# First modulation in four quarters, K and Q of the first head group projected together, and GpSimd on the remainders

## What was changed

- The first modulation is computed in four quarters. Each takes 512 columns of shift and 512 of scale together (16 steps of 1,024 elements as before, 64 in all), and gives four blocks of h. The 32 MB of `w_ada` come as 64 DMAs of 512 KB, with rows of 2 KB where they had 4 KB. All of x is requested ahead of them.
- After each quarter TensorE projects its four blocks of h into K (PSUM banks 0 to 3) and Q (banks 4 to 7) together, pieces of K and Q alternating. Bank 7 also takes the sums of the modulation, so ScalarE moves that bank's part of Q out after each of the first three quarters and VectorE adds the parts up later.
- The forget gate's 48 matmuls, which ran beside K, run in the V chunk; the norms, transposes and the gate's log and sum all move into the V chunk.
- The remainders of the 16 blocks of h and of the first 16 weight pieces (K and Q) are taken by GpSimd; VectorE took the 16 of h and all the weight pieces.
- Eight of the 16 accumulation steps over later columns of `w_ada` that ran beside the first group's Q and V move to the two retention stages.

```diff
--- before.py
+++ after.py
@@ -63,8 +63,11 @@
 N_OUT = D // COLS
 
 ADA = 1024
-ADA0_GROUPS = 2 * D // ADA
+ADA0_COLS = 512
+ADA0_GROUPS = D // ADA0_COLS
+ADA0_K = ADA0_COLS // P
 ADA0_RING = 4
+SUM_COLS = 2 * ADA0_K
...
@@ -433,11 +439,11 @@
 
         def first_chunk(g):
 
-            return WC if g == 0 else 0
+            return 2 * WC if g == 0 else 0
 
         pieces, group_at = {}, {}
         next_piece = 0
-        for stage, (c0, c1, count) in enumerate(((WC, 18, KT), (0, 18, 2 * KT), (0, 30, 40), (0, 28, 40))):
+        for stage, (c0, c1, count) in enumerate(((16, 21, 8), (0, 18, 32), (0, 30, 44), (0, 28, 44))):
...
                     sp.dma_start(ada_raw[:, j % 2, :],
                                  w_ada[:, j % KT, 2 * D + ADA * (j // KT):2 * D + ADA * (j // KT + 1)]).then_inc(ada_in[j % 2], 16)
 
+            def load_first(c):
+
+                hold(sp, w_split, c + 1)
+                k = 2 * (c // 2)
+                sp.dma_start(w_raw[:, c % WRING, :].rearrange("p (k n) -> p k n", k=2),
+                             w_in[:, k:k + 2, FOX_COL[c % 2]:FOX_COL[c % 2] + COLS]).then_inc(w_in_sem[c % WRING], 16)
+
+            for t in range(TT):
+                sp.dma_start(x_st[:, t, :], x_rows[t]).then_inc(x_in[t], 16)
+            first_after = {(0, 4): (0, 1), (0, 6): (2, 3), (1, 1): (4,), (1, 2): (5,), (1, 5): (6,), (1, 6): (7,)}
+            for g in (2, 3):
+                first_after.update({(g, 0): (4 * g,), (g, 2): (4 * g + 1,), (g, 5): (4 * g + 2,), (g, 7): (4 * g + 3,)})
             for g in range(ADA0_GROUPS):
-                m, a = g // 2, g % 2
                 for n in range(KT // 2):
 
                     hold(sp, ada0_used, KT * g + 2 * n + 2)
-                    sp.dma_start(ada0_raw[:, n % ADA0_RING, :].rearrange("p (k n) -> p k n", k=2),
-                                 w_ada[:, 2 * n:2 * n + 2, D * a + ADA * m:D * a + ADA * (m + 1)]).then_inc(ada0_in[n % ADA0_RING], 16)
-                    if g == 0 and n < TT:
-                        sp.dma_start(x_st[:, n, :], x_rows[n]).then_inc(x_in[n], 16)
-                    if 8 * a + n in (6, 8, 10, 12):
-                        load_w(w_in, FOX_COL[0], 4 * m + (8 * a + n - 6) // 2, 0)
+                    for a in range(2):
+                        sp.dma_start(ada0_raw[:, n % ADA0_RING, :, a, :],
+                                     w_ada0[:, 2 * n:2 * n + 2, a, ADA0_COLS * g:ADA0_COLS * (g + 1)]).then_inc(ada0_in[n % ADA0_RING], 16)
+                    for c in first_after.get((g, n), ()):
+                        load_first(c)
 
             for g in range(GROUPS):
                 for c in range(first_chunk(g), FOX_W):
                     load_w(w_in, FOX_COL[c // WC] + COLS * g, c, FOX_W * g)
-                    load_ada(g, c)
+                    load_ada(g, c - 2)
             for g in range(GROUPS):
                 for c in range(RET_W):
                     load_w(w_in, RET_COL[c // WC] + COLS * g, c, GROUPS * FOX_W + RET_W * g)
-                    load_ada(GROUPS + g, c)
+                    load_ada(GROUPS + g, c - 2)
+                load_ada(GROUPS + g, RET_W - 2)
...
@@ -627,6 +644,31 @@
                 pool.wait_ge(x_square, t + 1)
                 inverse_root(ssq[:, t:t + 1], rstd[:, t:t + 1], 1, D).then_inc(x_rstd, 1)
 
+            def split_h(k):
+
+                pool.wait_ge(act_rounded, k + 1)
+                pool.tensor_tensor(act_lo[:, k, :], act32[:, k, :], act_hi[:, k, :].bitcast(F32), ALU.subtract).then_inc(act_split, 1)
+
+            def split_w(c):
+
+                pool.wait_ge(w_rounded, c + 1)
+                pool.tensor_tensor(w_lo[:, c % WRING, :], w_raw[:, c % WRING, :], w_hi[:, c % WRING, :].bitcast(F32),
+                                   ALU.subtract).then_inc(w_split, 1)
+
+            split_w(0)
+            split_w(1)
+            for g in range(ADA0_GROUPS):
+                split_h(4 * g)
+                split_h(4 * g + 1)
+                if g == 0:
+                    split_w(2)
+                split_w(4 * g + 3)
+                split_h(4 * g + 2)
+                split_h(4 * g + 3)
+                if g < ADA0_GROUPS - 1:
+                    for c in range(4 * g + 4, 4 * g + 7):
+                        split_w(c)
+
             pool.wait_ge(xt_done, 4 * TT)
             pool.memset(neg_cum[:, :].bitcast(F32), 0.0).then_inc(bias_cleared, 1)
...
-            def modulate(m):
-
-                act.wait_ge(mod0_ready, m + 1)
-                act.wait_ge(xt_out, 4 + 4 * TT)
...
+            def modulate(k):
+
+                if k % ADA0_K == 0:
+                    act.wait_ge(mod0_ready, k // ADA0_K + 1)
+                act.activation(act32[:, k, :], act32[:, k, :], ACT.Identity, scale=mod_cols[:, 16 + k:17 + k],
+                               bias=mod_cols[:, k:k + 1]).then_inc(h_scaled, 1)
+                act.wait_ge(h_scaled, k + 1)
+                act.activation(act_hi[:, k, :], act32[:, k, :], ACT.Copy).then_inc(act_rounded, 1)
...
@@ -817,10 +858,23 @@
                 take_xt(t)
             act.wait_ge(f_in, 16)
             act.activation(f_hi[:, :, :], f_raw[:, :, :], ACT.Copy).then_inc(f_rounded, 1)
-            for m in range(2):
-                for c in range(4 * m, 4 * m + 4):
-                    round_w(c, 0, 0)
-                modulate(m)
+            act.wait_ge(xt_out, 4 + 4 * TT)
+            round_w(0, 0, 0)
+            round_w(1, 0, 0)
+            for g in range(ADA0_GROUPS):
+                modulate(4 * g)
+                modulate(4 * g + 1)
+                if g == 0:
+                    round_w(2, 0, 0)
+                round_w(4 * g + 3, 0, 0)
+                modulate(4 * g + 2)
+                modulate(4 * g + 3)
+                if g < ADA0_GROUPS - 1:
+                    for c in range(4 * g + 4, 4 * g + 7):
+                        round_w(c, 0, 0)
+
+                    act.wait_ge(w_used, WRING + 4 * g + 4)
+                    act.activation(q_parts[:, g, :], psum[:, 7, :], ACT.Copy).then_inc(q_part_out, 1)
 
             def forget_log():
...
@@ -858,21 +912,30 @@
                 z0 = FOX_CHUNKS * g
                     round_w(c, FOX_W * g, FOX_W // WRING * g)
-                    if g == 0 and c == 11:
-                        forget_log()
-                    if g == 0 and c == 13:
-                        forget_round()
-                    if g > 0:
+                    if g == 0:
+                        if c == 17:
+                            take_z(zst, z0)
+                            take_z(v_sb, z0 + 1, TT - 1, TT)
+                        if c == 19:
+                            for h in range(HG):
+                                take_heads(kT, h, h, head_cols[:, 1:2])
+                        if c == 20:
+                            forget_log()
+                            for h in range(HG):
+                                if h == 2:
+                                    forget_round()
+                                take_heads(qT, HG + h, h, head_cols[:, 0:1])
+                    else:
...
-                dve.wait_ge(ada0_sum, 2 + 2 * m + 2)
+                dve.wait_ge(ada0_sum, 2 + m + 1)
+                sh, sc = slice(ADA0_K * m, ADA0_K * (m + 1)), slice(KT + ADA0_K * m, KT + ADA0_K * (m + 1))
+                sums = psum[:, 7, 0:SUM_COLS]
...
-            def split_h(k):
-
-                dve.wait_ge(act_rounded, k + 1)
-                dve.tensor_tensor(act_lo[:, k, :], act32[:, k, :], act_hi[:, k, :].bitcast(F32), ALU.subtract).then_inc(act_split, 1)
...
+            def between(k):
+
+                if k == 7:
+                    take_vectors()
+                if k == 12:
+                    dve.wait_ge(f_rounded, 1)
+                    dve.tensor_tensor(f_lo[:, :, :], f_raw[:, :, :], f_hi[:, :, :].bitcast(F32), ALU.subtract).then_inc(f_split, 1)
+
             for g in range(ADA0_GROUPS):
-                a = g % 2
                 for k in range(KT):
                     n = k // 2
-                    src = ada0_raw[:, n % ADA0_RING, ADA * (k % 2):ADA * (k % 2 + 1)]
+                    src = ada0_raw[:, n % ADA0_RING, k % 2, :, :].rearrange("p a n -> p (a n)")
                     if k % 2 == 0:
-                        dve.wait_ge(ada0_in[n % ADA0_RING], 32 * g + 16 * (n // ADA0_RING + 1))
+                        dve.wait_ge(ada0_in[n % ADA0_RING], 64 * g + 32 * (n // ADA0_RING + 1))
                     if k == 0:
 
                         dve.wait_ge(ada0_sum, g + 1)
-                        dve.tensor_scalar(ada0_acc[:, a, :], src, c_cols[:, 0:1], None, ALU.mult).then_inc(ada0_used, 1)
+                        dve.tensor_scalar(ada0_acc[:, g % 2, :], src, c_cols[:, 0:1], None, ALU.mult).then_inc(ada0_used, 1)
                     else:
 
                         dve.wait_ge(ada0_used, 2 * ADA0_RING + KT * g + k)
-                        dve.scalar_tensor_tensor(ada0_acc[:, a, :], src, c_cols[:, k:k + 1], ada0_acc[:, a, :],
```

(178 more changed lines are left out.)

13 lines of the change are left out of this document (7 added, 6 removed).

## The computation

```python
mod = silu(c) @ w_ada[l] + b_ada[l]               # w_ada is 2048 x 12288: 96 MB
sh1, sc1, g1, sh2, sc2, g2 = jnp.split(mod[:, None, :], 6, axis=-1)
h = rms_norm(x, norm1_w[l]) * (1.0 + sc1) + sh1   # needs the first third of mod
z = h @ w_in[l]                                   # w_in is 2048 x 7176
qa, ka, va, fa, qb, kb, vb, gb = jnp.split(z, splits, axis=-1)
# forgetting attention (8 heads) on qa, ka, va with log_sigmoid(fa + forget_bias)
# retention (8 heads) on qb, kb, vb, gated by gb
x = x + g1 * (concat(o_a, o_b) @ w_out[l])
# then a top-2 mixture of 32 experts on rms_norm(x) modulated by sc2, sh2, times g2
```

## Baseline

| | |
|---|---|
| median of 3 executions | 2196.22 us (2194.11 to 2200.01) |
| the profiled execution | 2194.04 us, its span 2192.4 us |
| TensorE (PE) busy | 1971.3 us, 90% of the span |
| VectorE (DVE) busy | 1211.5 us, 55% |
| ScalarE (ACT) busy | 474.5 us, 22% |
| GpSimd (POOL) busy | 107.3 us, 5% |
| DMA | 630.97 MB, mean 288 GB/s |
| first projection matmul | at 77.3 us of the span |

### Its profile

How to read it: one execution, slowest core, us unless ns; L and a number is a source line. 1 busy time by engine, 2 the same in 40 slices (tenths; PEclk the granted TensorE clock), 3 DMA queues, 4 the chain that set the end, 5 groups by cost and what they waited for, 6 DMA issues and landing times.

```text
span 2192.4 us, 25579 instructions
## 1 busy us (share of the span) xinstructions
PE 1971.3 (90%) x9063; PEld 1172.4 (53%) x9063; DVE 1211.5 (55%) x1313; ACT 474.5 (22%) x704; POOL 107.3 (5%) x164
## 2 busy tenths in 40 slices
PE   2679999999999989899769999999999999999997
PEld 2457787788787778778643333333333333333332
DVE  5957456545665655533554555445545554554555
ACT  5223422232223212522101111111111111111111
POOL 2001000000000000200000000000000000000000
PEclk8789999999999999999879999999999999999998
DMA  9926175345555655734439999999999999999995
GB/s 374 379 103 221 57 254 197 107 144 201 203 183 194 217 175 176 244 100 144 186 107 417 407 414 414 403 402 402 411 403 405 409 411 401 397 411 400 397 412 231
DMA packets 133756, 630.97 MB, mean 288 GB/s; under 512 B 14112, under 2 KB 14216, under 8 KB 80064
## 3 DMA queue, kind: packets, MB, share of 16 engines
q1 hardware_dynamic: 126640, 602.98, 71.5%
q0 software_dynamic: 7056, 27.18, 3.8%
HBM read 628.49 MB, written 11.57 MB: 292 GB/s over the span
## 4 chain that ended last, share of the span: by engine, by line
PE 51%; DMA 35%; DVE 9%; issue 3%; ACT 1%; POOL 1%; SPq 1%; DVEq 0%; POOLq 0%; ACTq 0%
DMA m_raw<-in_w 31%; PE psum L1508 10%; PE psum L1510 10%; PE psum L1509 10%; PE psum L1798 9%; PE psum L1787 3%; DMA ada_raw<-in_w_ada 2%; DVE ada_acc L1081 2%; PE psum L1826 2%; PE psum L1559 1%; PE psum L1695 1%; PE psum L1585 1%; PE psum L1683 1%; DVE ada_acc L1127 1%; DVE h L1339 1%
## 5 line engine op out<-in xcount | busy, mean ns | idle before, releaser
L1798 PE MATMUL psum<-m_raw,xT 128*64 128x512 f32 x1056 | 513.1, 605 | 69.2 <-DMA m_raw<-in_w 59.2
L1799 PE MATMUL psum<-m_raw,xT 128*64 128x512 f32 x1056 | 515.5, 607 | 0.0
L1508 PE MATMUL psum<-w_hi,act_hi 128*128 128x512 f32 x1152 | 467.0, 405 | 28.8 <-DVE act_lo L1059 7.8
L1510 PE MATMUL psum<-w_hi,act_lo 128*128 128x512 f32 x1152 | 454.3, 394 | 0.0
L1509 PE MATMUL psum<-w_lo,act_hi 128*128 128x512 f32 x1152 | 453.8, 394 | 0.0
L1440 DVE TENSOR_TENSOR x<-x,psum 128x1024 f32<-128x1024 f32 x264 | 321.9, 1221 | 203.8 <-PE psum L1787 203.7
L1798 PEld LDWEIGHTS psum<-m_raw,xT 128*64 128x64 f32 x1056 | 122.1, 136 | 322.5 <-issue 320.2
L1064 DVE TENSOR_TENSOR w_lo<-w_raw,w_hi 128x1024 fp32r<-128x1024 f32 x144 | 175.8, 1223 | 212.6 <-ACT w_hi L781 210.7
L1508 PEld LDWEIGHTS psum<-w_hi,act_hi 128*128 128x128 f32 x1152 | 219.3, 190 | 82.4 <-DVE w_lo L1064 9.3
L1510 PEld LDWEIGHTS psum<-w_hi,act_lo 128*128 128x128 f32 x1152 | 219.3, 190 | 48.0
L1509 PEld LDWEIGHTS psum<-w_lo,act_hi 128*128 128x128 f32 x1152 | 219.7, 191 | 43.6
(11 more groups left out here) (264 smaller groups left out, 1469.6 us busy)
## 6 DMA issues: line engine op xcount, KB each, us to landing
m_raw<-in_w SPq DMA_DIRECT2D x396, 1024.0 KB, 23.5
ada_raw<-in_w_ada SPq DMA_DIRECT2D x128, 512.0 KB, 3.9
w_raw<-in_w_in SPq DMA_DIRECT2D x112, 512.0 KB, 4.8
ada_raw<-in_w_ada SPq DMA_DIRECT2D x32, 1024.0 KB, 9.7
w_raw<-in_w_out SPq DMA_DIRECT2D x32, 512.0 KB, 3.8
x_st<-in_x SPq DMA_DIRECT2D x4, 1024.0 KB, 15.8
x<-in_x POOLq DMA_DIRECT2D x4, 1024.0 KB, 14.3
h_dram<-h POOLq DMA_DIRECT2D x4, 1024.0 KB, 7.6
```

The lines of the kernel that those rows point to most:

```text
L1508: mm(psum[:, t, :], act_hi[:, k, tok], wh, start=k == 0, stop=False)
L1510: m = mm(psum[:, t, :], act_lo[:, k, tok], wh, start=False, stop=k == KT - 1)
L1798: mu = mm(psum[0:SLOTS, 4, :], xT[:, k, :], m_raw[c][:, cols], start=k == 0, stop=k == KT - 1)
L1799: mv = mm(psum[SLOTS:P, 4, :], xT[:, k, :], m_raw[c + 1][:, cols], start=k == 0, stop=k == KT - 1)
```

## Measured

Run time went up by 0.78%.

The changed kernel takes 2211.03 us (median of 5 executions, 2209.26 to 2218.62) against 2195.65 us for the kernel before beside it. The ratio is 1.0078, with a 95% interval of 1.0065 to 1.0091: it is slower by 15.4 us. The profiled execution has a span of 2207.0 us against 2192.4. The five executions lie in two groups, 2209 to 2211 and 2217 to 2219 us, and the profiled one is in the faster group, so a position read from a trace belongs to one execution, while the time of a kernel is a median.

The account below looks back on a forecast made before the run. The start was taken as bound by arrival and accumulation of 32 MB; 38 us from fewer remaining matmuls, less about 20 us late start and 4 us crowding in V, gave a 14 us gain: 2182 us, range 2156 to 2199.

Parts of the forecast that it names:

- What is left for TensorE at the last part of the modulation: After 126.71 us, 144 matmuls (33 us) remain before V instead of 312 (71 us), worth 38 us if the start holds.
- How much later the last part starts: Last quarter of the first modulation: about 20 us late, from GpSimd partly holding up VectorE's accumulation.
- GpSimd's own time: Before the last quarter GpSimd splits 15 weight pieces and 12 blocks: 27 us at VectorE's pace, assumed about twice that, 53 us.
- the full case: GpSimd's splitting also holds up VectorE's accumulation: the last one ends near 149 us instead of 120, gain shrinking to 9 us.
- The 2 KB rows of `w_ada`: Loads at the start: rows arriving more slowly, one part of the strongest opposite case, about 2202 us; no separate size.
- The crowded V chunk: First group's V chunk: 4 us lost where norms, transposes and the forget gate crowd into V.
- The sum: Forecast over the first 200 of 2196 us, ending at V: a gain of 14 us, 2182 us.

## Looking back

### Why the prediction was wrong

The kernel became slower by 15.4 us (2211.03 against 2195.65), where a gain of 14 us was forecast. The main cause is the table that spreads the later accumulation steps of the modulation over the chunks. With that table alone the kernel before took 2217.64 us instead of 2195.67, 22 us more. The prediction did not price it at all: it took the change to act on the first 200 us only. A second cause kept the start from gaining what was forecast: the remainders on GpSimd hold up VectorE, which is 10.7 us of the total.

- **What is left for TensorE at the last part of the modulation: right.** It was forecast that 144 instead of 312 matmuls remain, worth 38 us. From the start of the last part to the first attention scores TensorE took 106.5 us before (126.71 to 233.18) and 69.4 us after (158.91 to 228.28), 37.1 us less. About 3 us of this are not due to the fewer matmuls: with the table alone the same stretch took 103.0 us (126.29 to 229.33).
- **How much later the last part starts: mechanism right, size wrong.** 20 us were forecast, on partial holding up between GpSimd and VectorE; it was 32.2 us. GpSimd's own time was guessed well, 53 us. Estimated from the trace it is 51.1 us: 15 remainders of 1,024 elements at the 2.38 us that one took with VectorE idle beside it, and 12 of 512 elements at 1.28 us. The share of it that VectorE pays was set too low. Its accumulations, which read two SBUF operands, went from 1.28 to 1.95 us in the mean, 117.1 us instead of 77.0 for 60, so 40.1 us more. With the remainders back on VectorE they were at 1.283 us again and the last part started 13.5 us earlier, as much as the 40.1 us less the 26.6 us that these remainders take on VectorE (an estimate, at 1.22 and 0.69 us each). The forecast had the full case in it, with the last accumulation ending at 149 us as the bound of a 9 us gain, and weighted it too low; it ended at 153.5 us. The accumulations also began at 18.9 us, where 14 were assumed (8.2 before), as all of x is now requested ahead of them. The Trainium skill, "SBUF — State Buffer", states the rule. By its section "Who interferes with whom", a VectorE instruction with two SBUF inputs contends with a GpSimd instruction that reads SBUF, for a port pair that is held exclusively; by its section "Summary: rules for kernel authors", the one that comes second is blocked until the first is done. The trace agrees: 33 of the 60 accumulations took 1.28 us, 12 took 2.11 to 2.20 and 15 took 3.18 to 3.30, as many as there were remainders of 512 (12) and of 1,024 elements (15) beside them.
- **The cost of GpSimd: 10.7 us of the total.** With the remainders on VectorE and all else as changed, the kernel took 2200.35 us. That is still 4.7 us slower than before, so GpSimd alone does not explain the outcome.
- **The 2 KB rows of `w_ada`: no loss seen.** The prediction named them as a danger. With the remainders on VectorE the stream ran at 385 to 387 GB/s from 77 to 110 us, against 389 GB/s from 40 to 77 us before with 4 KB rows.
- **The crowded V chunk: about as forecast.** 4 us were allowed, and 1.1 us are seen (38.2 us of fewer matmuls less 37.1). Without the 3.4 us that the table alone takes from this stretch it is an estimated 4.5 us.
- **Everything up to the first scores** brought 4.9 us, against the 14 us forecast for the whole kernel. The table alone brings 3.9 us there, so the four quarters with GpSimd on the remainders brought about 1 us. With the remainders on VectorE the scores came 16.7 us earlier than before.
- **The step that failed: what happens after the start.** The sum ended at the V chunk and put the rest at nothing. But eight accumulation steps moved from the first head group to the two retention stages, and with them the ends of the 16-step groups, at each of which VectorE waits for TensorE, moved in every stage; the first retention stage got three ends instead of two. Eight steps are 10 us of work for an engine that is 55% busy, which looks free. It was not. From the first scores to the first expert the changed kernel lost 18.9 us, and the kernel before with only the table lost 20.0. TensorE stood 71.2 instead of 59.4 us there, and it was busy 7.1 us longer, an estimated 4.1 of them because the clock was granted at 0.50 (1.2 GHz) for longer, around the waits. At the longest stall of the kernel with only the table, 7.85 us, a group end held up the next piece of `w_ada`, SyncE requested no weight piece for 15.3 us behind it, and ScalarE and TensorE waited for that piece. At another, 4.50 us, the remainder that TensorE needed stood behind the group end and the four operations of the rotation in VectorE's order.
- **What does not explain it.** The changed order of the loads, alone, made the kernel before 3.0 us faster (2192.65), and undoing it in the changed kernel gave 2216.23 us, nothing back. Taking one more remainder ahead of each group end cut VectorE's standing there from 59.3 to 17.2 us and left the table's cost at 21.9 us, so it is not that standing by itself.
- **The books, by the traces.** The changed kernel: 4.9 us gained up to the first scores, 18.9 lost up to the first expert, 0.6 lost after it, together 14.6 (spans of 2207.0 and 2192.4 us). The kernel before with the table alone: 3.9 gained, 20.0 and 1.9 lost, together 18.0.

What stays open is how the table's 22 us divide between the eight more steps and the place of the group ends. The changed kernel with the old table was not run either. The traces speak for the place. The second head group has 32 steps with either table and lost 9.4 us with the changed one, where its ends fall at other chunks; of the two retention stages, which both got four steps more, the first lost 19.6 us and the second gained 8.9 (of which some is chance in the execution it is held against: the kernel before with only the order of the loads changed gained 5.5 there with 40 steps). Two ends of the first retention stage moved away from the rotation and the norms brought 6 us by the medians, within what the two intervals leave open; the two late stalls were gone and a new one of 5.66 us appeared where the steps now stood denser. Giving the pieces of `w_ada` a queue of their own, so that no weight piece stands behind them, was not tried, and neither was a spread that costs nothing.

### What to carry to other kernels

When a change to one stage also redistributes background work, price it where it lands: read the chunk in which each blocking wait will fall, what stands behind that wait in the same engine's order and in the order in which the loads are requested, and how far ahead of the bound engine they are. A mean busy share of 55% says nothing about that. Time that a helper engine stands is not yet a cost either: here 42 us of it were removed and nothing came back. Before giving work to GpSimd, look at what VectorE runs beside it: if both read two operands from SBUF, add GpSimd's time to VectorE's line (here 40.1 of an estimated 51.1 us arrived there) and compare the sum with leaving the work where it is (26.6 us).

### What was not expected of the hardware

The exclusion is nearly complete and takes turns. With VectorE idle beside it a remainder of 1,024 elements took GpSimd 2.38 us, and two of 512 elements took 2.65 us together:

```profile
157.58 2.65 POOL L650 TENSOR_TENSOR act_lo<-act,act_hi 128x512 fp32r<-128x512 f32 x2 [7.84 <-ACT act_hi L816]
160.19 2.38 POOL L655 TENSOR_TENSOR w_lo<-w_raw,w_hi 128x1024 fp32r<-128x1024 f32 x1
```

Beside the accumulations the remainders of 1,024 elements took 2.45 to 3.43 us, and the accumulations 1.28 to 3.30 us instead of 1.28. So the durations in the profile contain the blocked time, and both engines look full (9.72 and 10.00 of 10 us) while they mostly take turns: from 124.5 to 141.4 us VectorE did seven accumulations and GpSimd six remainders, which alone would take 9.0 and 9.9 us (an estimate from the times above), together 18.9 in 16.9 us. Neither starves the other.
